# A convolution channel block handed from TensorE to ScalarE and GpSimd, six modulation tiles moved, and expert tiles in another order of buffers

## The chip, the cores and the metric

The kernel runs on one core of a Trainium2 chip, as one program in fp32. The metric is the device time of that core in microseconds. A core has five engines that take instructions from queues of their own: TensorE (PE, with its weight loads shown as PEld), VectorE (DVE), ScalarE (ACT), GpSimd (POOL) and SyncE (SP), which here starts the weight transfers. Engines wait for each other through semaphores.

## The reference, cut to what matters

The input is 256 tokens of width 1024. A first block of two layers is followed by a second block of two layers with other mixers. Of the first block:

```
for layer in range(2):
    h = rms_norm(x, attn_norm_g[layer])
    q, k_c, v_c, k_s, v_s, k_w, v_w, g_logit, u = split(h @ w_in[layer])
    attn = nsa_attention(...)                 # compressed, selected and window branches, 8 heads
    conv = conformer_conv(u, conv_w, conv_b, ln_g, ln_b)
    x = x + concat([attn, conv]) @ w_out[layer]
    h = rms_norm(x, ffn_norm_g[layer])
    x = x + (swiglu(h) if layer == 0 else moe_swiglu(h, router, ...))   # 8 experts, top 2

def conformer_conv(u, ...):
    a, g = split(u); h = a * sigmoid(g)
    y = depthwise_conv(h, 31 taps, causal) + conv_b     # 512 channels
    return silu(layer_norm(y))
```

The second block uses modulation vectors, which are `c @ w_ada` and `c_ctx @ w_ada`; its first mixer also projects a context of 256 tokens (`ctx`), after an RMS norm and modulation of its own.

## The kernel before

All weights come in tiles of 1 MB through `ring`, six slots in SBUF, in an order written out in one list (`stream`, L575 and on); SP starts a load as soon as the slot's last user has let go (`load`, L745). The order of instructions on every engine is written by hand. What an engine does in the front of an attention layer (projections, compression, norms, rotary embedding) follows the table FRONT (L57): "u0" to "u3" are the convolution's input, "kv" the compressed keys and values, "q0", "q1", "s0", "s1", "g" further projections, "ada" a modulation tile. The 48 modulation tiles (`ada_tiles`, L917) are spread over both layers' fronts, over the attention batches (MODS_BESIDE, one tile after each of the twelve) and the last six over the router's stage. Eight tiles make a group, which `turn_mod` (L942) transposes. It is four matmuls that wait for ACT's copy of the row.

The convolution's 512 channels stand as four blocks of 128 partitions. DVE computes three of them, one multiply-and-add of 128x256 for each tap (`taps`, L2819), placed after the items of FRONT by the table TAPS_AFTER and after the first attention batches. It computes them in `bigc` from the padded input in `big`. The fourth block (TENSOR_CHANNEL) is done by PE: ACT makes 31 diagonal matrices of 128x128 (`make_diagonals`, L2001) in the items kv and q0, into the buffers `biasb` and `xc`, and PE multiplies the padded input by each, eight after the first scores, eight after the window branch's key transposes, and fifteen before the first batch's output (`multiply_taps`, L1572). ACT copies that sum out of PSUM (L1918).

In the attention, batch i's scores come from PE, DVE and ACT do the softmax, PE transposes the probabilities, and DVE copies these transposes to `probT` (L2299) before PE makes the output. PE's transposes, its scores and its modulation tiles stand in one queue in order.

In layer 1, the router's stage picks two experts a token. Each expert then has 46 weight tiles: gate and up tiles in two parts (L1293; in the first part 1 MB each, in the second 768 KB) and 14 down tiles (L1310, L1319). For these, ten slots are used: the ring's six, then `xc`, `biasb` and the two halves of `prob`, numbered 6 to 9 (`moe_place`, L615). A slot is taken by tile m modulo ten. The token rows are scattered to a table in HBM and gathered back for the experts by POOL (L828, L832); the gather for experts 1 to 7 runs while expert 0 is computed. When the experts are done, SP loads `ctx` to `xc`. ACT takes its squares (`context_stats`, L1975, which writes to the second half of `prob` and waits for slot 9), DVE makes a scaled identity, PE turns the context with it (L1329), and DVE puts the result into the first half of `prob` (`take_context`, waits for slot 8). After that PE projects it with x's first weights (L982), while the last expert's rows go out, come back and are added to x by DVE (L2691).

Of the kernel before, what the change touches and what calls it, by code (L numbers as in the profile page):

```python
# [20 lines left out]
ALU = mybir.AluOpType  # L21
# [3 lines left out]
P = 128  # L25
# [10 lines left out]
TENSOR_CHANNEL = 3  # L36
TAPS_AT_ONCE = 8
# [13 lines left out]
MODS_BESIDE = 12  # L51
MODS_ROUTER = 6
# [203 lines left out]
def build(nc, a, out):  # L256
    ctx = ExitStack()
    with ctx:
# [22 lines left out]
        conv_diagonal = sem("conv_diagonal")  # L281
        conv_multiplied = sem("conv_multiplied")
# [264 lines left out]
        diagonals = [biasb[:, P * k:P * k + P] for k in range(16)] + [xc[:, P * k:P * k + P] for k in range(TAPS - 16)]  # L547
# [27 lines left out]
        for l in range(2):  # L575
# [10 lines left out]
            for _ in range(MODS_BESIDE):  # L586
                stream.append(("tile",) + ada_tile(*next(mods)))
            stream += [("tile",) + row_tile(w_out[l], t) for t in range(4)]
            if l == 0:
                stream.append(("ffn", W["ffn_w_gate"][0], W["ffn_w_up"][0], 0, W["ffn_w_down"][0], FF1 // COLW))  # L590
            else:
                stream += [("tile",) + ada_tile(*n) for n in mods] + [("moe",)]
# [215 lines left out]
        def _(pool):  # L808
# [7 lines left out]
            pool.sem_inc(slot_free[7], 1)  # L816
            pool.sem_inc(y_free, 1)
            cleared = 16 * (NE * CAP // P)
# [4 lines left out]
            pool.wait_ge(slots_written, cleared)  # L823
            pool.wait_ge(rows_wanted, 1)
# [70 lines left out]
        def _(pe):  # L895
# [21 lines left out]
            def ada_tiles(count, last=False):  # L917


                for _ in range(count):  # L920
                    at_slot = slot_free[pos["tile"] % SLOTS]
# [14 lines left out]
                    if part == KC // 2 - 1:  # L936
                        ins.then_inc(mod_filled, 1)
                        mark_used(at_slot if last else tile_used)
                    else:
                        ins.then_inc(at_slot if last else tile_used, 1)  # L940
# [62 lines left out]
            def attention(batches, layer1=False, mods=0, beside=None, conv=None, behind_sums=False, meanwhile=None,  # L1003
# [105 lines left out]
                for i in range(last + 1):  # L1109
# [11 lines left out]
                    if i < mods:  # L1121
                        ada_tiles(1)
# [20 lines left out]
            def project_out(src, res, conv=False, beside=None, begun=False):  # L1143
# [5 lines left out]
                for q in range(1, QT) if begun else range(QT):  # L1149
                    for t in range(4):  # L1150
# [9 lines left out]
                        if q:  # L1160
                            ins.then_inc(tile_used, 1)
# [406 lines left out]
            for l in range(2):  # L1568
                fresh = xv
                taps_at = [0]  # L1570

                def multiply_taps():  # L1572

                    if taps_at[0] == 0:
                        pe.wait_ge(conv_padded, l + 1)
                    for k in range(taps_at[0], min(TAPS, taps_at[0] + TAPS_AT_ONCE)):
                        pe.wait_ge(conv_diagonal, l * TAPS + k + 1)
                        ins = pe.matmul(po[:, S:2 * S], diagonals[k], padded[:, TENSOR_CHANNEL, k:k + S],
                                        start=(k == 0), stop=(k == TAPS - 1), skip_group_check=True)
                        ins.then_inc(conv_multiplied, 1)  # L1580
                    taps_at[0] += TAPS_AT_ONCE

                def rest_of_taps(part):
                    if part == 0:
                        multiply_taps()
                    else:
                        pe.wait_ge(conv_taken, l + 1)

                def window_keys():
                    multiply_taps()  # L1590
# [133 lines left out]
                def conv_sums(i):  # L1724
                    if i == 0:
                        multiply_taps()
                        multiply_taps()
# [14 lines left out]
                attention(first_batches(), mods=MODS_BESIDE, conv=conv_sums, meanwhile=rest_of_taps, late_keys=window_keys)  # L1742
                pe.wait_ge(mixed_attn, due("mixed_attn"))
                project_out(hTv, xv, conv=True)
                if l == 1:
                    pe.sem_inc(slot_free[SLOTS], 1)
                if l == 0:
                    ffn(hTv, FF1 // COLW, xv)
                else:
                    t, filled, uses, emptied = bank()  # L1750
                    pe.wait_ge(emptied, uses)
                    ada_tiles(2, last=True)
                    for q in range(QT):
                        if q:
                            turn_tokens(xv, q)
                            ada_tiles(1, last=True)
# [7 lines left out]
                    ada_tiles(2, last=True)  # L1764
# [10 lines left out]
                    ada_tiles(MODS_ROUTER - 5, last=True)  # L1775
                    turn_mod(48 // (KC // 2) - 1).then_inc(ada_done, 1)
                    pe.sem_inc(tile_used, MODS_ROUTER)
# [18 lines left out]
        def _(act):  # L1796
# [6 lines left out]
            def norm_stats(src, between=None, added=False):  # L1803
                act.activation(scrap[:, :], scrap[:, :], ACT.Sqrt)
                for q in range(QT):
# [6 lines left out]
                    act.activation(prob[:, 2048 + q * D:2048 + q * D + D], src[:, q, :], ACT.Square,  # L1812
# [49 lines left out]
            def exps(batches, mods_beside=0, conv=None):  # L1862
# [40 lines left out]
                for i, b in enumerate(batches):  # L1903
# [11 lines left out]
                    if conv is not None and i == 0:  # L1915
                        o = COL["conv_b"] + CC * conv + TENSOR_CHANNEL
                        act.wait_ge(conv_multiplied, (conv + 1) * TAPS)
                        act.activation(y[:, TENSOR_CHANNEL, :], po[:, S:2 * S], ACT.Identity, bias=colA[:, o:o + 1])\  # L1918
                           .then_inc(conv_taken, 1)
                    if i < mods_beside:  # L1920
                        mod_rows(1)
# [75 lines left out]
            for l in range(2):  # L1997
# [3 lines left out]
                def make_diagonals(first, last):  # L2001

                    if l and first == 0:
                        act.wait_ge(conv_multiplied, TAPS)
                    for k in range(first, last):
                        act.activation(diagonals[k], ident, ACT.Copy,
# [1256 lines left out]
```

## Time and profile before

| | |
|---|---|
| timed runs, median (lowest, highest) | 2716.68 us (2713.44, 2718.12) |
| profiled execution, its own time | 2712.24 us |
| its span, mean granted PE clock | 2710.4 us, 0.99 |
| busy: PE, DVE, ACT, POOL | 97%, 44%, 16%, 4% |
| HBM traffic over the span | 236 GB/s |

The profile shows one execution. Times in it are from the span's start: the front of layer 0 is at 50 to 103 us, its attention begins at 103, layer 1's front and attention are at 480 to 571 and 571 to 641, the router's stage is at 671 to 692, the experts run from 692.6 to 1568.5, and the second block follows. A busy PE is not PE at its peak.

### The profile page before, as it was taken

To read this page: it belongs to the slowest core of one execution; us is meant where nothing else is said; L and a number is where in the kernel's file an instruction comes from. 1 tells how busy PE (TensorE), PEld (TensorE's weight loads), DVE (VectorE), ACT (ScalarE), POOL (GpSimd) and SP (SyncE) were. 2 spreads that over 40 slices of the span, in tenths; PEclk is the share of its full clock that TensorE was granted. 3 is DMA by queue.
4 is the path that set the end of the run, shared out by engine and by line. 5 is a ranking of instruction groups with operands and counts; after the bars stand their busy time and mean duration, and the time that the engine had idled before them with its cause. 6 is when DMAs were issued, how large, how long until landed. Compare 5 with 4: busy or idle time off the path is not lost.

```text
span 2710.4 us, 48469 instructions
## 1 busy us (share of the span) xinstructions
PE 2623.0 (97%) x20545; PEld 1720.8 (63%) x20545; DVE 1181.6 (44%) x2850; ACT 447.1 (16%) x1058; POOL 109.0 (4%) x142
## 2 busy tenths in 40 slices
PE   7899999989899999999999999999989999999998
PEld 6659984765344343343443477599458967876993
DVE  5745675664110110110101156466666665344675
ACT  2231000223011010110110113310041001132000
POOL 1000000000100000000000010100010000040001
PEclk9989999999999999999999999999999999999999
DMA  7546555865999999999999957245405553231552
GB/s 222 197 145 217 175 168 181 265 213 192 346 419 419 418 416 411 410 419 411 409 419 408 418 173 119 60 157 171 172 31 171 169 173 125 78 94 63 180 166 91
DMA packets 237951, 642.98 MB, mean 237 GB/s; under 512 B 19769, under 2 KB 153281, under 8 KB 206896
## 3 DMA queue, kind: packets, MB, share of 16 engines
q1 hardware_dynamic: 230320, 618.02, 61.5%
q0 software_dynamic: 6752, 20.51, 3.3%
q8 instruction: 164, 2.69, 0.4%
q10 hardware_dynamic: 672, 1.41, 0.1%
q14 instruction: 43, 0.35, 0.0%
HBM read 626.82 MB, written 13.08 MB: 236 GB/s over the span
## 4 chain that ended last, share of the span: by engine, by line
PE 89%; DVE 7%; DMA 2%; issue 1%; ACT 0%; POOL 0%; DVEq 0%; ACTq 0%; POOLq 0%; SPq 0%
PE pacc L1219 14%; PE pacc L1293 11%; PE pt L982 9%; PE pacc L1310 7%; PE pt L1293 7%; PE pt L1219 6%; PE pacc L1257 6%; PE pacc L1158 4%; PE pada L1319 4%; PE po L1293 3%; PE pt L1257 3%; PE pt L1196 2%; PE pt L1716 2%; PE pacc L1034 2%; DVE prob L2236 2%; PE pacc L1138 2%
## 5 line engine op out<-in xcount | busy, mean ns | idle before, releaser
L2576 DVE TENSOR_TENSOR gateb<-kT,pt 128x512 f32<-128x512 f32 (+1 forms) x32 | 19.9, 621 | 531.3 <-PE pt L1293 530.6
L1293 PE MATMUL pacc<-ring,bigc 128*32 128x512 f32 (+1 forms) x1920 | 188.9, 550 | 1.1 <-DVEq L2567 1.1
L982 PE MATMUL pt<-ring,hT 128*128 128x256 f32 x832 | 186.0, 383 | 1.9 <-DVEq L2110 1.0
L982 PEld LDWEIGHTS pt<-ring,hT 128*128 128x128 f32 x832 | 157.8, 191 | 28.1 <-issue 5.8
L1219 PE MATMUL pacc<-probT,prob 128*128 128x128 f32 x1440 | 170.6, 275 | 0.0
L1219 PEld LDWEIGHTS pacc<-probT,prob 128*128 128x128 f32 x1440 | 165.6, 192 | 0.0
L1310 PE MATMUL pacc<-ring,bigc 128*32 128x512 f32 x1280 | 154.2, 592 | 0.0
L1293 PEld LDWEIGHTS pacc<-ring,bigc 128*32 128x32 f32 x1920 | 75.4, 110 | 110.6 <-issue 108.2
L1293 PE MATMUL pt<-ring,bigc 128*32 128x512 f32 (+1 forms) x1280 | 141.0, 551 | 4.0 <-DMA ring<-in_moe_w_up 4.0
L1257 PE MATMUL pacc<-prob,chunks 128*128 128x512 f32 x282 | 136.3, 592 | 0.0
L2362 DVE TENSOR_TENSOR prob<-ring 128x512 f32<-128x512 f32 x86 | 59.5, 692 | 153.7 <-PE pacc L1219 107.0
L1886 ACT ACTIVATE prob<-prob,den 128x256 f32<-128x256 f32 (+3 forms) x192 | 99.1, 517 | 126.1 <-DVEq L2264 122.0
L2592 DVE COPY work<-pada 32x512 f32<-32x512 f32 x16 | 11.0, 689 | 220.3 <-PE pada L1319 220.1
L1310 PEld LDWEIGHTS pacc<-ring,bigc 128*32 128x32 f32 x1280 | 50.3, 110 | 85.4 <-issue 83.9
L1293 PEld LDWEIGHTS pt<-ring,bigc 128*32 128x32 f32 x1280 | 50.0, 110 | 78.9 <-issue 72.2
L982 PE MATMUL pt<-ring,prob 128*128 128x256 f32 x448 | 98.2, 379 | 1.0 <-DVEq L2528 1.0
L1963 ACT ACTIVATE kT<-pacc 128x512 f32<-128x512 f32 (+1 forms) x48 | 26.2, 545 | 441.5 <-PE pacc L1293 441.5
L1257 PEld LDWEIGHTS pacc<-prob,chunks 128*128 128x128 f32 x282 | 53.6, 190 | 67.5 <-issue 67.0
L982 PEld LDWEIGHTS pt<-ring,prob 128*128 128x128 f32 x448 | 84.7, 190 | 12.5 <-issue 1.1
L1219 PE MATMUL pacc<-hT,ring 128*128 128x128 f32 x736 | 89.7, 275 | 0.0
L1219 PEld LDWEIGHTS pacc<-hT,ring 128*128 128x128 f32 x736 | 85.9, 192 | 0.0
L1158 PE MATMUL pacc<-ring,hT 128*128 128x512 f32 x192 | 83.9, 593 | 1.8 <-DVEq L2348 1.8
(468 smaller groups left out, 4294.5 us busy)
## 6 DMA issues: line engine op xcount, KB each, us to landing
ring<-in_moe_w_down SPq DMA_DIRECT2D x80, 1024.0 KB, 17.1
ring<-in_w_gate_up SPq DMA_DIRECT2D x66, 1024.0 KB, 5.1
ring<-in_w_ada SPq DMA_DIRECT2D x48, 1024.0 KB, 5.4
ring<-in_moe_w_gate SPq DMA_DIRECT2D x48, 1024.0 KB, 7.9
ring<-in_moe_w_up SPq DMA_DIRECT2D x48, 1024.0 KB, 19.3
ring<-in_w_down SPq DMA_DIRECT2D x33, 1024.0 KB, 4.9
ring<-in_moe_w_gate SPq DMA_DIRECT2D x32, 768.0 KB, 15.3
ring<-in_moe_w_up SPq DMA_DIRECT2D x32, 768.0 KB, 13.0
```

Of the source, the lines that this page charges most:

```text
L982: ins = pe.matmul(t[:, q * 256:q * 256 + n], src[:, k, q * P:q * P + P], w[:, k, 0:n], start=(k == 0), stop=(k == KC - 1))
L1034: ins = pe.matmul(pacc[:, o:o + b.nk], qTv[base:base + HD, qc, b.qt * P:b.qt * P + P], attention_view(b, j), start=True, stop=True)
L1138: ins = pe.matmul(pacc[:, h * 512:h * 512 + 512], src[:, 2 * t + k, 0:P], w[:, k, h * 512:h * 512 + 512], start=(t == k == 0), stop=(t == ...
L1158: ins = pe.matmul(pacc[:, o:o + 512], src[:, kc, q * P:q * P + P], w[:, k, h * 512:h * 512 + 512], start=(kc == 0), stop=(kc == KC - 1))
L1196: ins = pe.matmul(pt[cc][:, j * S + lo:j * S + lo + P], tiles[j][:, k, cc * P:cc * P + P], half(k, q), start=(k == 0), stop=(k == KC - 1))
L1219: ins = pe.matmul(bank_[:, o:o + P], left(k), right(k), start=(k == 0), stop=(k == 3))
L1257: ins = pe.matmul(down_bank[m][:, 0:512], left[m], right[m], start=(g == 0), stop=(g == groups - 1), skip_group_check=True)
L1293: ins = pe.matmul(into[32 * j:32 * j + 32, 0:w].rearrange("p (t n) -> p t n", n=2 * 32), hcurv[:, kc, 32 * g:32 * g + 32], strip_columns(t ...
L1310: ins = pe.matmul(down_main[32 * j:32 * j + 32, :], actT[:, 2 * t + k, 32 * g:32 * g + 32], w[:, k, 512 * h:512 * h + 512], start=(t == k ...
L1319: ins = pe.matmul(down_rest[32 * j:32 * j + 32, :], actT[:, 2 * t + k, 32 * g:32 * g + 32], w[:, k, 512:1024], start=(t == 0), stop=last, ...
L1886: act.activation(prob[:, o:o + b.nk], prob[:, o:o + b.nk], ACT.Exp, scale=-1.0, bias=den[:, 8 + (i % 4) * 4 + j:9 + (i % 4) * 4 + j], accu ...
L2362: go(ve.tensor_tensor(s1, a21, a22, ALU.add))
```

## The change

Three things are changed together.

- The fourth channel block of the convolution (now LAST_CHANNEL) leaves PE. ACT makes 31 products of 128x256, tap by input, at the same two items kv and q0, in eight groups of four taps. POOL adds the groups up in `xc`, in six adds of 128x1024 and one of 128x768, folds the sum with one add of 128x512 and one of 128x256, and writes the block's row of `bigc`. From the fifth group on ACT waits for POOL to have emptied the buffer.
- The last six modulation tiles move from the router's stage into layer 1's attention: after batches 0, 2, 4, ... two tiles are done instead of one. The router's stage keeps the last `turn_mod` alone.
- Expert tiles take their slots in the order 6, 7, 0, 1, 8, 9, 2, 3, 4, 5. Slots 6 and 7 (`xc`, `biasb`) are given free by POOL after layer 1's convolution sums, 0 and 1 by the last two modulation tiles, 8 and 9 (`prob`) by PE at the attention's end, and 2 to 5 by the output projection's four tiles. The squares of the norm before the feed-forward part go to `work`, which is why `prob` need not wait for them.

```diff
-TENSOR_CHANNEL = 3
-TAPS_AT_ONCE = 8
+LAST_CHANNEL = 3
+TAPS_AT_ONCE = 4
-MODS_BESIDE = 12
-MODS_ROUTER = 6
+MODS_BESIDE = ((1,) * 12, (2, 1) * 6)
+MOE_ORDER = (6, 7, 0, 1, 8, 9, 2, 3, 4, 5)
...
-            i = m % MOE_SLOTS
+            i = MOE_ORDER[m % MOE_SLOTS]
...
+            def add_taps(l):
+                for g in range(1, PRODUCT_GROUPS):
+                    n = min(TAPS_AT_ONCE, TAPS - TAPS_AT_ONCE * g) * S
+                    pool.wait_ge(conv_product, l * TAPS + min(TAPS, TAPS_AT_ONCE * (g + 1)))
+                    if g > 1:
+                        pool.wait_ge(conv_added, l * (PRODUCT_GROUPS + 1) + g - 1)
+                    pool.tensor_tensor(tap_sums[:, 0:n], tap_sums[:, 0:n], tap_products[g % 3][:, 0:n], ALU.add)\
+                        .then_inc(conv_added, 1)
...
+            add_taps(1)
+            for i in (6, 7):
+                pool.sem_inc(slot_free[i], 1)
...
-                def multiply_taps():
...
-                        ins = pe.matmul(po[:, S:2 * S], diagonals[k], padded[:, TENSOR_CHANNEL, k:k + S],
-                                        start=(k == 0), stop=(k == TAPS - 1), skip_group_check=True)
...
-                    ada_tiles(2, last=True)
+                    turn_mod(48 // (KC // 2) - 1).then_inc(ada_done, 1)
...
-                        act.activation(diagonals[k], ident, ACT.Copy,
-                                       scale=convv[:, TENSOR_CHANNEL, l * TAPS + k:l * TAPS + k + 1]).then_inc(conv_diagonal, 1)
+                        if n == 0 and g > 3:
+                            act.wait_ge(conv_added, l * (PRODUCT_GROUPS + 1) + g - 3)
...
+                            act.activation(into[:, n * S:n * S + S], src, ACT.Copy, scale=wk).then_inc(conv_product, 1)
```

On PE, at the start of layer 0's attention, these rows stand before (`big` is the padded input, `biasb` and `xc` hold the diagonals, `po` is a PSUM bank):

```order
-L1034 MATMUL pacc<-kT,qT 128x128 x4
-L1578 MATMUL po<-big,biasb 128x256 x8
-L953 MATMUL pt<-const,big 128x128 x2
-L1034 MATMUL pacc<-kT,qT 128x128 x4
-L1578 MATMUL po<-big,biasb 128x256 x8
-L953 MATMUL pt<-const,prob 15x128 x4
-L1034 MATMUL pacc<-kcT,qT 128x15 x4
-L946 MATMUL pada<-const,modrow 128x4x2 x2
-L931 MATMUL pada<-ring,cond 32x256 x8
-L1578 MATMUL po<-big,xc 128x256 x15
```

and these now:

```order
+L1063 MATMUL pacc<-kT,qT 128x128 x4
+L982 MATMUL pt<-const,big 128x128 x2
+L1063 MATMUL pacc<-kT,qT 128x128 x4
+L982 MATMUL pt<-const,prob 15x128 x4
+L1063 MATMUL pacc<-kcT,qT 128x15 x4
+L975 MATMUL pada<-const,modrow 128x4x2 x2
+L960 MATMUL pada<-ring,cond 32x256 x8
+L1104 MATMUL po<-const 128x256
```

The 31 rows of L1578 are gone, and nothing stands in their place; layer 1 differs likewise, with a second modulation tile after every other batch.

On POOL these rows stand now ahead of `slot_rows<-kT`, which before came right behind `posi<-in_positions` (the same nine rows stand behind `slot_rows<-kT` once more, for layer 1):

```order
+L828 TENSOR_TENSOR xc<-xc,biasb 128x1024 x2
+L828 TENSOR_TENSOR xc<-xc 128x1024
+L828 TENSOR_TENSOR xc<-xc,biasb 128x1024 x2
+L828 TENSOR_TENSOR xc<-xc 128x1024
+L828 TENSOR_TENSOR xc<-xc,biasb 128x768
+L831 TENSOR_TENSOR xc<-xc 128x512
+L834 TENSOR_TENSOR bigc<-xc 128x256
+L844 DMA slot_rows<-kT 128x1024 x6
```

Before, POOL had no arithmetic until the second block.

On SP, the end of the expert loop and what follows it, before, with the waits:

```order
L797 DMA ring<-in_moe_w_down 128x2048
L797 ISA [waits slot_free4]
L797 DMA ring<-in_moe_w_down 128x2048
L797 ISA [waits slot_free5]
L797 DMA ring<-in_moe_w_down 128x2048
L797 ISA [waits slot_free0]
L797 DMA ring<-in_moe_w_down 128x2048
L797 ISA [waits slot_free1]
L797 DMA ring<-in_moe_w_down 128x2048
L799 DMA xc<-in_ctx 128x2x1024 [waits slot_free6]
```

and now:

```order
L800 ISA [waits slot_free6]
L800 DMA xc<-in_moe_w_down 128x2048
L800 ISA [waits slot_free7]
L800 DMA biasb<-in_moe_w_down 128x2048
L800 ISA [waits slot_free2]
L800 DMA ring<-in_moe_w_down 128x2048
L800 ISA [waits slot_free3]
L800 DMA ring<-in_moe_w_down 128x2048
L800 ISA [waits slot_free8]
L800 DMA prob<-in_moe_w_down 128x2048
L800 ISA [waits slot_free9]
L800 DMA prob<-in_moe_w_down 128x2048
```

The last six tiles of an expert, and of the last expert too, lie now in `xc`, `biasb`, two ring slots and the two halves of `prob`, where before they lay in the ring alone; `ctx` goes to `xc`.

## Rows read from the trace of the kernel before

**Rows 1.** The page's chain that ended last, shares by engine

```profile
PE 89%; DVE 7%; DMA 2%; issue 1%; ACT 0%; POOL 0%; DVEq 0%; ACTq 0%; POOLq 0%; SPq 0%
```

**Rows 2.** Timeline of VectorE, layer 0's front: start, us, engine line op, count [idle before]

```profile
66.60 0.69 DVE L2868 TENSOR_TENSOR big<-pt,gain 128x512 f32<-128x512 f32 x1
...
69.61 6.42 DVE L2830 SCALAR_TENSOR_TENSOR bigc<-big,convw,bigc 128x256 f32<-128x256 f32 x16 [0.26 <-DVE prob L2883]
...
76.53 0.69 DVE L2868 TENSOR_TENSOR big<-pt,gain 128x512 f32<-128x512 f32 x1 [0.50 <-ACT work L2030]
```

**Rows 3.** Timeline of TensorE in the same stretch

```profile
89.56 0.63 PE L1674 MATMUL pt<-const,prob 128*128 128x32 f32 x4 [1.64 <-DVEq L2110]
```

**Rows 4.** Timeline of VectorE, layer 1's front

```profile
532.70 0.69 DVE L2868 TENSOR_TENSOR big<-pt,gain 128x512 f32<-128x512 f32 x1 [0.33 <-ACT work L2030]
...
545.49 0.69 DVE L2868 TENSOR_TENSOR big<-pt,gain 128x512 f32<-128x512 f32 x1 [1.37 <-ACT work L2030]
```

**Rows 5.** GpSimd's groups: busy us, mean ns of one | idle

```profile
L877 POOL TENSOR_TENSOR work<-work 128x1024 f32<-128x1024 f32 x1 | 2.4, 2360 | 259.8 <-DVEq L3233 259.8
...
L889 POOL TENSOR_TENSOR gateb<-gateb,work 128x512 f32<-128x512 f32 x1 | 1.7, 1712 | 0.0
```

**Rows 6.** Timeline of GpSimd, second block

```profile
1706.63 2.00 POOL L871 TENSOR_TENSOR biasb<-biasb,const 128x1024 f32<-128x1024 f32 x1 [1.77 <-DMA biasb<-skew_scratch]
```

**Rows 7.** Timeline of VectorE at the same time

```profile
1706.68 1.97 DVE L2259 TENSOR_TENSOR den<-sink,den 128x4 f32<-128x4 f32 x1
```

**Rows 8.** The one line L2259: min, median, max

```profile
L2259 DVE TENSOR_TENSOR den<-sink,den x16: 161/163/1971, 1663.1 to 1998.7; 128x4 f32<-128x4 f32 x16
```

**Rows 9.** ScalarE's groups

```profile
L1820 ACT ACTIVATE bigc<-bigc 128x256 f32<-128x256 f32 x2 | 0.8, 417 | 0.0
```

**Rows 10.** Timeline of VectorE, start of layer 0's attention

```profile
109.73 0.42 DVE L2976 COPY kT<-pt 128x256 f32<-128x256 f32 x1 [2.44 <-PE pt L953]
...
126.41 0.69 DVE L2299 COPY probT<-pt 128x512 f32<-128x512 f32 x1 [5.46 <-PE pt L953]
```

**Rows 11.** Timeline of VectorE, start of layer 1's attention

```profile
577.93 0.42 DVE L2976 COPY kT<-pt 128x256 f32<-128x256 f32 x1 [2.41 <-PE pt L953]
...
583.41 0.68 DVE L2299 COPY probT<-pt 15x512 f32<-15x512 f32 x1 [2.18 <-PE pt L953]
...
594.07 0.69 DVE L2299 COPY probT<-pt 128x512 f32<-128x512 f32 x1 [7.41 <-PE pt L953]
```

**Rows 12.** Timeline of TensorE, layer 1's attention: one modulation tile, one wait

```profile
594.60 1.07 PE L931 MATMUL pada<-ring,cond 128*32 128x256 f32 x16
...
617.09 0.70 PE L1075 MATMUL po<-const 128*128 128x256 f32 x2 [1.61 <-DVEq L2340]
```

**Rows 13.** Timeline of TensorE, expert 0

```profile
692.58 15.66 PE L1293 MATMUL pacc<-ring,bigc 128*32 128x512 f32 x144 [1.10 <-DVEq L2567]
...
730.86 2.36 PE L1293 MATMUL pt<-ring,bigc 128*32 128x512 f32 x16 [2.02 <-DMA ring<-in_moe_w_up]
...
742.15 3.83 PE L1293 MATMUL pacc<-xc,bigc 128*32 128x384 f32 x24 [2.48 <-DMA xc<-in_moe_w_gate]
...
759.32 1.50 PE L1293 MATMUL pt<-ring,bigc 128*32 128x384 f32 x16
```

**Rows 14.** Timeline of SyncE's queue, first expert loads

```profile
672.36 13.34 SPq L797 DMA_DIRECT2D ring<-in_moe_w_gate  x6
```

**Rows 15.** Stretches of expert 0: busy by engine, PEclk, DMA share, GB/s

```profile
702.50:712.50 10.00, 10.00 (x100) 3.73 (x96) 0.00 (x0) 0.60 (x1) 3.00 (x4) 1.00 1.01 424
...
722.50:732.50 10.00, 7.98 (x76) 2.63 (x72) 0.00 (x0) 0.00 (x0) 0.00 (x0) 0.99 1.02 267
```

**Rows 16.** Timeline of ScalarE, end of the experts

```profile
1562.71 1.28 ACT L1979 ACT_TABLE_LOAD   x1 [36.04 <-DMA xc<-in_ctx]
```

**Rows 17.** Timeline of TensorE, end of the experts

```profile
1568.65 3.83 PE L1329 MATMUL pacc<-turner,xc 128*128 128x128 f32 x32
...
1573.47 20.96 PE L982 MATMUL pt<-ring,prob 128*128 128x256 f32 x96 [0.98 <-DVEq L2528]
```

More of the change, by code:

```diff
@@ L546, in build @@
         turned_in = prob[:, 0:2 * P]
-        diagonals = [biasb[:, P * k:P * k + P] for k in range(16)] + [xc[:, P * k:P * k + P] for k in range(TAPS - 16)]
+        tap_sums = xc[:, 0:TAPS_AT_ONCE * S]
+        tap_products = [xc[:, TAPS_AT_ONCE * S:2 * TAPS_AT_ONCE * S]] + \
+                       [biasb[:, TAPS_AT_ONCE * S * i:TAPS_AT_ONCE * S * (i + 1)] for i in range(2)]
         glog = small[:, 0:QT * 24].rearrange("p (t n) -> p t n", t=QT)
@@ L585, in build @@
                     stream.append(("tile",) + col_tile(w_in[l], *IN_TILE[item]))
-            for _ in range(MODS_BESIDE):
+            for _ in range(sum(MODS_BESIDE[l])):
                 stream.append(("tile",) + ada_tile(*next(mods)))
@@ L591, in build @@
             else:
-                stream += [("tile",) + ada_tile(*n) for n in mods] + [("moe",)]
+                stream.append(("moe",))
         stream += [("tile",) + col_tile(W["swa_w_qkv_2"][0], 256 * j) for j in QKV_TILES[0]]
@@ L915, in _, with user_of, ada_tiles @@
             ada_at = [0]
-            def ada_tiles(count, last=False):
+            def user_of(n):
+                return slot_free[n % SLOTS] if pre_moe - SLOTS <= n < pre_moe else tile_used
+            def ada_tiles(count):
                 for _ in range(count):
-                    at_slot = slot_free[pos["tile"] % SLOTS]
+                    used = user_of(pos["tile"])
                     group, part = divmod(ada_at[0], KC // 2)
@@ L937, in ada_tiles @@
                         ins.then_inc(mod_filled, 1)
-                        mark_used(at_slot if last else tile_used)
+                        mark_used(used)
                     else:
-                        ins.then_inc(at_slot if last else tile_used, 1)
+                        ins.then_inc(used, 1)
             def turn_mod(n):
@@ L1001, in behind, with attention @@
                 return ins
-            def attention(batches, layer1=False, mods=0, beside=None, conv=None, behind_sums=False, meanwhile=None,
+            def attention(batches, layer1=False, mods=(), beside=None, conv=None, behind_sums=False, meanwhile=None,
                           out_of=None, late_keys=None):
@@ L1801, in _, with norm_stats @@
                 act.dma_start(dst, src).then_inc(rows_loaded, 16)
-            def norm_stats(src, between=None, added=False):
+            def norm_stats(src, between=None, added=False, aside=prob[:, 2048:4096]):
                 act.activation(scrap[:, :], scrap[:, :], ACT.Sqrt)
@@ L1914, in exps @@
                         act.sem_inc(probT_odd, 1)
[L1915 to L1921, printed above, removed]
+                    if mods_beside:
+                        mod_rows(mods_beside[i])
                     if conv is not None and i == CONV_SUMS[0] + 2:
@@ L2054, in _ @@
                 ins.then_inc(mixed_conv, 1)
-                norm_stats(xv)
+                norm_stats(xv, aside=work[:, :])
                 if l == 0:
```

80 lines of the change are left out of this document (37 added, 43 removed).

## The prediction

> **What bounds the kernel now.** I read the chain that ended last first. PE carries 89% of it, VectorE 7%, DMA 2%, GpSimd and ScalarE nothing [rows 1]. So a change of this kind is worth what it does in the few stretches where PE waits, and those I read as timelines, one by one.
>
> In the fronts PE and VectorE go in step. Both have the convolution's or the projections' work to do without a pause: VectorE's taps run in blocks (sixteen in 6.42 us, 0.40 us each), and between 57 and 89 us it stands still for 0.26 and 0.50 us only [rows 2]. PE has two banks for projections and gets one back when VectorE has emptied it, so it waits for VectorE, the last time for 1.64 us before "gt" [rows 3]. In layer 1 VectorE has 0.33 and 1.37 us of idle at the same places [rows 4]. What makes VectorE later by more than these idle times makes the front longer.
>
> At the start of both attentions it is the other way round. VectorE waits for PE's transposes of the window keys (2.44 us) and of the second batch's probabilities (5.46 us) [rows 10], in layer 1 for 2.41, 2.18 and 7.41 us [rows 11], and what PE does meanwhile are mostly the 31 convolution products.
>
> In expert 0 PE waits for weights: 2.02 us at 730.86, 2.48 us at 742.15, and behind the second it runs slower (24 products in 3.83 us) [rows 13]. The first expert load is issued at 672.36 [rows 14]. DMA is full from then on, and the rate that it moves is 267 GB/s at 722 to 732 us [rows 15], where the token rows are gathered.
>
> At the experts' end ScalarE starts the context's squares at 1562.71, when the context has landed [rows 16], and PE turns the context at 1568.65, right behind its last expert product [rows 17].
>
> **The change part by part.** *GpSimd's sums against VectorE's taps.* GpSimd has an add of 128x1024 at 2.36 us [rows 5]. Per layer it gets six, and by size one of 1.77 (three quarters), 1.18 (half) and 0.59 us (a quarter): 14.16 + 3.54 = 17.7 us in nine instructions. They run between 57 and about 90 us, beside the taps. Does this cost VectorE anything? Where GpSimd's L871 ran for 2.00 us from 1706.63 [rows 6], VectorE's L2259, two inputs from SBUF, started at 1706.68 and took 1.97 us [rows 7]; its median is 0.163 us [rows 8]. It ended with GpSimd's instruction. The reverse is seen too: GpSimd's half add took 1.71 us in one case [rows 5], half of 2.36 is 1.18. So an add and a VectorE instruction with two SBUF inputs keep each other out, and a tap (padded input and running sum) is one. The evacuations of PSUM have one.
>
> The Trainium skill says this as a rule ("SBUF — State Buffer", section Who interferes with whom): a VectorE instruction with two SBUF inputs contends with a GpSimd instruction that reads SBUF, and the one that comes second blocks fully. This case's trace agrees, with the 1.97 us above. By a rule that the two engines never meet, the sum below would lose its largest term.
>
> The trace does not show who wins in a queue of taps, so two bounds. Lower: each of the nine adds gets in only where VectorE leaves the shared inputs, at an evacuation, and hides under it and its gap, some 0.83 us on average (0.69 and 0.26 us are such rows [rows 2]): 17.7 − 9 × 0.83 = 10.2 us a layer. Upper: add and tap alternate, and only the first add hides under the evacuations of "kv": 17.7 − 2.36 = 15.3. Off go the idle times, 0.76 us in layer 0 [rows 2] and 1.70 in layer 1 [rows 4]: 9.4 to 14.5 and 8.5 to 13.6. Together 17.9 to 28.1 us; I take the middle, **+23.0**. If GpSimd were let in only where VectorE idles anyway, the sums would end late in the attention and cost nothing; below nothing it cannot go, since no VectorE work is taken away. ScalarE's part, 31 products instead of 31 diagonals, is 31 × 0.417 [rows 9] = 12.9 us in a stretch where it has little else.
>
> *The 31 products leave PE.* Layer 0: VectorE's waits for PE of 2.44 and 5.46 us shrink to the transposes that stay, about 0.4 us: **−7.5**, with ends −4 and −9 (VectorE's own six taps after the batch become the bound). Layer 1: 2.41 + 2.18 + 7.41 less 0.8 for the transposes that stay = −11.2.
>
> *Six modulation tiles.* Each is 1.07 us of PE [rows 12], pitch about 1.0. The first falls into the gap just made. Five more and a turn of a group (four matmuls, 0.6) are 5.6 us; the turn has to wait for ScalarE's copy behind a batch's exponentials, for which I put the one long wait of that stretch, 1.61 us [rows 12]: 7.2. PE has such waits to fill, in which I let 2.2 us disappear: +5.0. Emptier batches at the start may bring PE's lower clock for a few microseconds, +2.7. So −11.2 + 5.0 + 2.7 = **−3.5** for layer 1's attention, with ends −8 and +1. In the router's stage the tiles lay beside the chain of norm, logits and gates; leaving them out is worth **0** (−1 to +2.5, the second if PE, idle there, comes to the first products at the lower clock).
>
> *Expert loads.* From 692.58 to 759.32 PE takes 66.74 us for 16 tiles of 1 MB and 8 of 768 KB. Six of the first take 15.66 us [rows 13], 2.61 each, so all would take 16 × 2.61 + 8 × 1.96 = 57.4: 9.3 us are waiting and slow clock. Loads that begin at the attention's end, some 30 us before 672.36, fill all ten slots by 692. During the gather DMA brings about (424 − 267) GB/s less for 30 us, some 4.7 MB; ten tiles stand against that: **−9.3** (−10 to −5).
>
> *The experts' end.* The last tile of the last expert lies now in the second half of `prob`, which the context's squares write. ScalarE, which could start at 1562.71, starts behind PE's last product, at about 1568.6: 5.9 us later. Behind these squares on its queue stands the copy of the last expert's rows, with its way out, back and into x; and PE's turn of the context, 4 us behind the start, comes at 1572.6 instead of 1568.65. PE stands idle for these 4 us and has little before it to be warm for the projection. Before it waits 0.98 us there [rows 17]. I take **+7.5**, 5.9 and 1.6 for the clock, ends +4 and +9.
>
> *Sum.* 23.0 − 7.5 − 3.5 + 0 − 9.3 + 7.5 = +10.2 us. On the profiled execution's own 2712.24 us that is 2722.4; this execution lies 4.4 us under the median of the timed runs, so on that scale I say 2716.68 + 10.2 = **2726.9 us**.
>
> **Rivals.** *The lock costs nothing.* The adds slip into VectorE's waits, or the front has slack that I don't see. For it: VectorE is 44% busy over the whole span. Against it: not in these 32 us, and the 1.97 us. Then −12.8: 2703.9, faster. This also is what follows if the end's wait alone is real.
>
> *The lock costs half,* because GpSimd's adds reach into VectorE's norm work or only some collide: +11.5 instead of 23.0, sum −1.3, about 2715, no change.
>
> *Full alternation and slow clock.* At 28.1 us, with PE waiting in short pieces and running at its lower level in the fronts (24 products in 3.83 us is such a piece), +5 for that, and attention gains at −4 and 0: 28.1 + 5 − 4 − 0 − 9.3 + 7.5 = +27.3: 2744.
>
> *The early loads don't help.* The gather takes as much as ten tiles can cover, and the waits only come some tiles later: the 9.3 us stay, +19.5, 2736. Against it: 4.7 MB is less than ten tiles.
>
> **How the numbers follow.** A measurement of this kernel tells 0.2%, 5.4 us, from no change. The forecast has 0.45, its own range 2720 to 2735 (0.42 slower, 0.03 the same). No lock 0.22, faster. Half a lock 0.18: 0.05 faster, 0.13 the same. Alternation with slow clock 0.08 and no help from early loads 0.07, both slower. Faster 0.27, same 0.16, slower 0.57. The range from 2703 to 2743 leaves out about half of the first rival and half of the third.
>
> **What would show it.** Right: VectorE's taps in the fronts of up to 2.8 us, or pauses of about 2.4 between taps, opposite GpSimd's adds; the first scores later by 9 to 14 us in both layers; the second batch's probabilities copied without a long wait for PE; no wait for weights in expert 0; ScalarE's squares of the context behind PE's last product. Wrong would be taps at 0.40 us pitch beside adds of 2.36 us, or adds that wait until the attention and take 0.5 us more of VectorE in all; the sign would then be the other.

## The result

The changed kernel is slower by about a quarter of a per cent. Thirteen timed runs of each kernel, on the same chips, have medians of 2720.7 us (2717.8 to 2725.2) for the changed one and 2711.7 us (2708.2 to 2719.5) for the one before; the ratio is 1.0027, with a 95% interval of 1.0017 to 1.0038, which is +7.3 us (4.6 to 10.3) on 2711.7. The forecast was +10.2 us and 2726.9 us.

The two profiled executions differ by 10.0 us of span (2720.4 against 2710.4). Cut at eight points that both programs have (the first scores of each attention, the first products of each output projection and of the experts, expert 0's first product with an up tile of its second part, the turn and the projection of the context), they differ like this:

| stretch | before | after | difference | predicted |
|---|---|---|---|---|
| start to first scores, layer 0 | 102.97 | 118.60 | +15.6 | +12 (half of 23.0) |
| its attention, to the output projection | 80.54 | 68.68 | −11.9 | −7.5 |
| feed-forward part, layer 1's front | 387.73 | 398.94 | +11.2 | +11 (the other half) |
| layer 1's attention | 69.94 | 65.45 | −4.5 | −3.5 |
| output projection, router's stage | 51.40 | 54.75 | +3.4 | 0 |
| expert 0 to its second part's up tiles | 66.74 | 57.51 | −9.2 | −9.3 |
| experts to the turn of the context | 809.33 | 813.40 | +4.1 | the next two |
| turn to projection of the context | 4.82 | 5.98 | +1.2 | together +7.5 |
| the rest | 1136.93 | 1137.09 | +0.2 | 0 |

**Layer 0's front.** These are VectorE's rows of the changed kernel (start, us, engine, line, operation, count, idle time before); they answer to [rows 2].

```profile
56.81 5.12 DVE L2858 TENSOR_TENSOR bigc<-bigc,colC 128x240 f32<-128x240 f32 x2
61.96 0.42 DVE L2852 COPY bigc<-pt 64x256 f32<-64x256 f32 x1
...
65.09 12.48 DVE L2833 SCALAR_TENSOR_TENSOR bigc<-big,convw,bigc 128x256 f32<-128x256 f32 x9
77.49 0.81 DVE L2830 TENSOR_SCALAR bigc<-big,convw,colA 128x256 f32<-128x256 f32 x1
...
79.52 0.69 DVE L2871 TENSOR_TENSOR big<-pt,gain 128x512 f32<-128x512 f32 x1
...
82.95 6.42 DVE L2833 SCALAR_TENSOR_TENSOR bigc<-big,convw,bigc 128x256 f32<-128x256 f32 x16 [0.26 <-DVE prob L2886]
92.16 0.69 DVE L2871 TENSOR_TENSOR big<-pt,gain 128x512 f32<-128x512 f32 x1 [2.78 <-ACT work L2038]
```

And GpSimd's at the same time:

```profile
56.70 2.35 POOL L828 TENSOR_TENSOR xc<-xc,biasb 128x1024 f32<-128x1024 f32 x1 [45.35 <-ACT biasb L2015]
59.20 2.38 POOL L828 TENSOR_TENSOR xc<-xc,biasb 128x1024 f32<-128x1024 f32 x1 [0.15 <-POOL xc L828]
...
66.32 5.14 POOL L828 TENSOR_TENSOR xc<-xc,biasb 128x1024 f32<-128x1024 f32 x2 [2.22 <-ACT biasb L2015]
71.61 2.34 POOL L828 TENSOR_TENSOR xc<-xc 128x1024 f32<-128x1024 f32 x1
...
77.37 0.79 POOL L834 TENSOR_TENSOR bigc<-xc 128x256 f32<-128x256 f32 x1
```

Two adds of VectorE (L2858) take 5.12 us where GpSimd's first two adds run. Nine taps take 12.48 us: taken one by one in the trace, the first four follow each other at 0.40 us, and the other five are held for 2.58, 2.56, 2.56, 2.02 and 1.48 us, each until 0.3 us behind the end of one of GpSimd's adds. As soon as GpSimd has ended, sixteen taps take 6.42 us again, the 0.40 us of [rows 2]. Here GpSimd is hardly slowed (5.14 us for two adds, 2.34 for one). So in this row the two take turns, one add, one tap. VectorE's copies from PSUM (L2852) take 0.42 us beside the third add. The evacuation of q0 comes at 79.52 instead of 66.60. PE waits for VectorE for 14.27 us in one piece, where the longest such wait of this front was 1.64 us [rows 3]:

```profile
80.41 1.94 PE L1654 MATMUL pt<-ring,bigc 128*32 128x128 f32 x32 [14.27 <-DVEq L2113]
82.28 9.21 PE L1011 MATMUL pt<-ring,hT 128*128 128x256 f32 x32
...
105.18 0.63 PE L1683 MATMUL pt<-const,prob 128*128 128x32 f32 x4 [1.64 <-DVEq L2113]
...
118.60 0.62 PE L1063 MATMUL pacc<-kcT,qT 64*128 64x15 f32 x8 [0.67 <-DVEq L2918]
```

Behind that wait PE is slower. Its granted clock, 1.00 (2.4 GHz) at 66 to 85 us before, is 0.50 (1.2 GHz) at 70 to 80 us, while PE stands idle, and 0.68 on the mean of 80 to 90. The 32 products of q1 take 9.21 us at 82.28. In the kernel before they took:

```profile
68.72 7.14 PE L982 MATMUL pt<-ring,hT 128*128 128x256 f32 x32
```

**Layer 1's front.** Again taps are held beside adds, two in 4.12 us and four in 6.37; the evacuation of q1 is 14.1 us later than in [rows 4], of which it brought 3.8 along from layer 0. Here GpSimd is held too.

```profile
535.04 5.24 DVE L2833 SCALAR_TENSOR_TENSOR bigc<-big,convw,bigc 128x256 f32<-128x256 f32 x13
540.31 0.69 DVE L2871 TENSOR_TENSOR big<-pt,gain 128x512 f32<-128x512 f32 x1
541.15 4.12 DVE L2833 SCALAR_TENSOR_TENSOR bigc<-big,convw,bigc 128x256 f32<-128x256 f32 x2
...
545.62 6.37 DVE L2833 SCALAR_TENSOR_TENSOR bigc<-big,convw,bigc 128x256 f32<-128x256 f32 x4
...
559.59 0.68 DVE L2871 TENSOR_TENSOR big<-pt,gain 128x512 f32<-128x512 f32 x1
```

```profile
538.11 6.89 POOL L828 TENSOR_TENSOR xc<-xc,biasb 128x1024 f32<-128x1024 f32 x2 [3.56 <-ACT biasb L2015]
545.14 2.35 POOL L828 TENSOR_TENSOR xc<-xc 128x1024 f32<-128x1024 f32 x1
```

Of the 6.89 us the first add has 4.40. Five taps that start behind it pass at 0.40 us each, and it ends 2.2 us behind the start of the evacuation at 540.31. Only from there on do the two take turns. The kernel with the convolution alone shows the same (4.41 us). What decides which of the two gets in first is not shown.

**The attentions' starts.** VectorE's long waits for PE, 2.44 and 5.46 us in [rows 10], are gone: the window keys are copied after 0.24 us and the second batch's probabilities with no wait at all.

```profile
123.15 0.42 DVE L2979 COPY kT<-pt 128x256 f32<-128x256 f32 x1 [0.24 <-DVE den L2239]
...
134.61 0.69 DVE L2302 COPY probT<-pt 128x512 f32<-128x512 f32 x1
```

In layer 1 the extra modulation tiles stand two together (32 matmuls, 1.93 us), and the turn of a group waits 3.04 us for ScalarE's copy, for which the prediction had put 1.61 us [rows 12].

```profile
604.19 1.93 PE L960 MATMUL pada<-ring,cond 128*32 128x256 f32 x32
...
625.33 0.67 PE L975 MATMUL pada<-const,modrow 128*128 128x8 f32 x4 [3.04 <-ACT modrow L1850]
```

**Expert 0.** The first ten tiles are asked for from 646.42 on, 60 us ahead of the first product. DMA is nearly idle at 686 to 706 (76 GB/s, share 0.19; the columns are those of [rows 15]), and the only wait for weights is 0.28 us, where [rows 13] had 2.02 and 2.48 (and the trace one of 1.96 between them).

```profile
686.00:706.00 20.00, 14.52 (x70) 13.91 (x68) 8.97 (x38) 3.55 (x4) 3.96 (x4) 0.54 0.19 76
```

```profile
706.42 2.78 PE L1322 MATMUL pacc<-xc,bigc 128*32 128x512 f32 x24 [1.10 <-DVEq L2570]
...
742.96 1.92 PE L1322 MATMUL pt<-prob,bigc 128*32 128x512 f32 x16 [0.28 <-DMA prob<-in_moe_w_up]
...
763.93 1.47 PE L1322 MATMUL pt<-prob,bigc 128*32 128x384 f32 x16
```

**The experts' end.** ScalarE's squares start at 1573.29, behind PE's last product, and PE waits 4.22 us for the scaled identity; in [rows 16] ScalarE started at 1562.71, some 6 us ahead of it.

```profile
1573.29 1.28 ACT L1977 ACT_TABLE_LOAD   x1 [42.02 <-PEq L1400]
```

```profile
1572.07 1.04 PE L1348 MATMUL pada<-prob,bigc 128*32 128x512 f32 x8
1577.33 5.47 PE L1358 MATMUL pacc<-turner,xc 128*128 128x128 f32 x32 [4.22 <-DVE turner L2518]
1583.31 16.86 PE L1011 MATMUL pt<-ring,prob 128*128 128x256 f32 x77 [0.51 <-DVEq L2531]
```

### The profile page after: what moved, and what is told of

Read it like the earlier page. It is cut to its first block, busy times and chain, and to the rows that moved or that the text cites. A ratio compares the mean times of both kernels' runs of the same rounds, so it can differ in the third digit from the quotient of the medians.

```text
span 2720.4 us, 48246 instructions
## 1 busy us (share of the span) xinstructions
PE 2605.7 (96%) x20421; PEld 1648.6 (61%) x20421; DVE 1207.2 (44%) x2850; ACT 453.5 (17%) x1056; POOL 147.8 (5%) x160
## 4 chain that ended last, share of the span: by engine, by line
PE 57%; issue 20%; PEld 10%; DVE 9%; DMA 1%; ACT 1%; PEldq 0%; POOL 0%; DVEq 0%; ACTq 0%; POOLq 0%; SPq 0%
PE pacc L1248 14%; PE pt L1011 9%; PE pt L1248 6%; PE pacc L1286 6%; PEld pacc L1322 3%; PE pt L1286 3%; DVE bigc L2833 3%; PE pacc L1187 3%; PEld pt L1322 2%; PE pt L1225 2%; PEld pacc L1339 2%; PE pacc L1063 2%; PE pt L1725 2%; DVE prob L2239 2%; PE pacc L1167 2%
## 5 line engine op out<-in xcount | busy, mean ns | idle before, releaser
L1322 PE MATMUL pacc<-ring,bigc 128*32 128x384 f32 (+1 forms) x1920 | 181.2, 528 | 0.0
L1322 PEld LDWEIGHTS pacc<-ring,bigc 128*32 128x32 f32 x1920 | 63.1, 110 | 113.9 <-issue 113.9
L1339 PE MATMUL pacc<-ring,bigc 128*32 128x512 f32 x1024 | 121.6, 592 | 0.0
L1322 PE MATMUL pt<-ring,bigc 128*32 128x384 f32 (+1 forms) x1024 | 108.0, 539 | 0.0
L2833 DVE SCALAR_TENSOR_TENSOR bigc<-big,convw,bigc 128x256 f32<-128x256 f32 x180 | 90.3, 572 | 3.4 <-DVE prob L2886 0.5
L1339 PEld LDWEIGHTS pacc<-ring,bigc 128*32 128x32 f32 x1024 | 33.3, 110 | 74.9 <-issue 74.9
```

The costliest lines, as they stand in the source:

```text
L1322: ins = pe.matmul(into[32 * j:32 * j + 32, 0:w].rearrange("p (t n) -> p t n", n=2 * 32), hcurv[:, kc, 32 * g:32 * g + 32], strip_columns(t ...
L1339: ins = pe.matmul(down_main[32 * j:32 * j + 32, :], actT[:, 2 * t + k, 32 * g:32 * g + 32], w[:, k, 512 * h:512 * h + 512], start=(t == k ...
L2833: go(ve.scalar_tensor_tensor(out=y[:, cc, :], in0=src, scalar=wk, in1=y[:, cc, :], op0=ALU.mult, op1=ALU.add))
```

## The experiments

Every kernel was timed in five rounds beside the kernel before, in three sets in which that kernel's medians were 2712.2, 2714.7 and 2712.1 us; kernels of different sets, and the changed kernel, are therefore compared by their ratios to it. The stretches of their profiled executions, cut at the same points, in us:

| kernel | front 0 | att. 0 | FFN, front 1 | att. 1 | router | expert 0 | experts | turn | ratio to before (95%) |
|---|---|---|---|---|---|---|---|---|---|
| before | 102.97 | 80.54 | 387.73 | 69.94 | 51.40 | 66.74 | 809.33 | 4.82 | |
| changed | 118.60 | 68.68 | 398.94 | 65.45 | 54.75 | 57.51 | 813.40 | 5.98 | 1.0027 (1.0017 to 1.0038) |
| tiles only | 101.02 | 75.45 | 389.95 | 78.45 | 51.07 | 58.67 | 813.41 | 6.53 | 1.0012 (1.0002 to 1.0022) |
| convolution only | 117.06 | 68.20 | 399.10 | 59.52 | 53.11 | 66.68 | 809.34 | 4.81 | 1.0027 (1.0017 to 1.0037) |
| changed, tail in ring | 118.55 | 68.66 | 398.91 | 65.44 | 54.77 | 57.99 | 809.32 | 4.81 | 1.0013 (1.0002 to 1.0024) |
| tiles only, tail in ring | 100.84 | 79.16 | 389.68 | 78.30 | 50.99 | 58.02 | 809.32 | 4.95 | 0.9992 (0.9981 to 1.0003) |
| four early tiles | 99.83 | 75.59 | 390.08 | 68.73 | 52.95 | 60.01 | 809.46 | 4.82 | 0.9969 (0.9960 to 0.9978) |
| changed, tail, taps in PSUM without kv's | 118.76 | 71.78 | 399.99 | 71.84 | 50.89 | 57.83 | 809.32 | 4.87 | 1.0023 (1.0014 to 1.0032) |
| four early tiles, conv. off PE, taps in PSUM without kv's | 118.43 | 68.14 | 400.18 | 63.45 | 51.33 | 59.17 | 809.36 | 4.82 | 0.9991 (0.9977 to 1.0005) |
| changed, tail, taps in PSUM with kv's | 107.11 | 68.93 | 389.93 | 71.97 | 50.97 | 58.41 | 809.32 | 4.81 | 0.9964 (0.9951 to 0.9977) |
| four early tiles, conv. off PE, taps in PSUM with kv's | 108.79 | 71.69 | 392.35 | 63.61 | 49.66 | 60.74 | 809.33 | 4.82 | 0.9923 (0.9910 to 0.9936) |

**Tiles only.** The kernel before with the second and third part of the change.

```diff
+MODS_BESIDE = ((1,) * 12, (2, 1) * 6)
+MOE_ORDER = (6, 7, 0, 1, 8, 9, 2, 3, 4, 5)
...
+                    for i in (6, 7, 8, 9):
+                        pe.sem_inc(slot_free[i], 1)
```

> The kernel before with the second and third part of the change alone: six modulation tiles in layer 1's attention, expert tiles in the new order of buffers; the convolution's fourth block stays on PE. Theory (the terms add up): expert 0 -9.2 us, layer 1's attention +4.3 for the five tiles that find no gap, router's stage +3.4 since PE is left without work there and comes to the projections at its lower clock, experts' end +5.3: about +4 us on before, first expert product about 7 to 8 us later, no wait for weights in expert 0. Rival (the slow router's stage comes from the emptied attention, not from the tiles that left it): the router's stage is as long as before, sum about 0.

2715.3 us median, +3.3 us by the ratio. Expert 0 gives 8.1 us, the end costs 4.1 + 1.7. The extra tiles cost 8.5 us in layer 1's attention, twice what the theory said. With the convolution still on PE there may be no gap to take the first of them, which is argued and not shown; the mean granted clock there fell from 0.95 to 0.91. The router's stage is not longer (51.07 against 51.40), so that its +3.4 in the changed kernel does not come from the leaving tiles alone. The rival has that point, and the theory's sum came out right by errors that cancel.

**Convolution only.**

```diff
-                    multiply_taps()
...
+            add_taps(0)
...
+            add_taps(1)
```

> The kernel before with the convolution part alone: ScalarE's products and GpSimd's sums, modulation tiles and expert tiles as before. Theory (adds and taps keep each other out): taps beside adds take up to 2.8 us each, first scores of layer 0 later by 16, of layer 1's front by 11 more; both attentions' starts give back 7.4 and about 9; sum +8 to +12 us. Rival (the fronts got longer for another reason, the modulation tiles or the ScalarE products): fronts of the old length, sum -16.

2719.1 us median, +7.3 us by the ratio, just under the theory's +8 to +12. The fronts are longer by 14.1 and 11.4 us, as in the changed kernel and with the modulation tiles as before, so the convolution part alone makes them so; the attentions are shorter by 12.3 and 10.4.

**The last six tiles of an expert in the ring.**

```diff
-            i = MOE_ORDER[m % MOE_SLOTS]
+            i = MOE_ORDER[m % MOE_SLOTS] if m < 4 * MOE_SLOTS else m % MOE_SLOTS
```

> The changed kernel, but tiles 40 to 45 of each expert take the ring's six slots instead of xc, biasb, two ring slots and prob, so that slot 9 is free long before the last product. Theory (the squares of the context wait for the last tile's buffer): ScalarE's squares start as soon as the context has landed, PE's turn of the context follows the last product within 0.2 us, and the time is 5 us less than the changed kernel's. Rival (the copy of the last rows, not the squares, sets the end): no gain.

2716.0 us median, 3.8 us under the changed kernel by the ratios, whose intervals overlap; the profiles say 5.3 us for this place, and their rows are clear. The squares start at 1565.82, when the context has landed, and the turn follows PE's last product without a wait. The columns "experts" and "turn" are back at the values of before.

```profile
1565.82 1.28 ACT L1977 ACT_TABLE_LOAD   x1 [34.17 <-DMA xc<-in_ctx]
```

```profile
1572.46 1.04 PE L1348 MATMUL pada<-ring,bigc 128*32 128x512 f32 x8
1573.64 3.83 PE L1358 MATMUL pacc<-turner,xc 128*128 128x128 f32 x32
1578.45 20.96 PE L1011 MATMUL pt<-ring,prob 128*128 128x256 f32 x96 [0.98 <-DVEq L2531]
```

**Both: tiles only, tail in the ring.**

```diff
+MODS_BESIDE = ((1,) * 12, (2, 1) * 6)
+            i = MOE_ORDER[m % MOE_SLOTS] if m < 4 * MOE_SLOTS else m % MOE_SLOTS
```

> The kernel before with modulation tiles and expert tiles moved as in the change, the convolution on PE as before, and tiles 40 to 45 of each expert in the ring. Theory: the sum of the first kernel of this set less the 5.3 us at the end: about -1 to -2 us on before. Rival (the early loads are worth more or less than the sum says): outside of -5 to +2.

2709.9 us, −2.2 us by the ratio with an interval that reaches no change: what expert 0 gains, the moved modulation tiles take.

**Four early tiles.** The convolution and the modulation tiles are as before; SyncE asks for the first four tiles of expert 0 ahead of the six modulation tiles.

```diff
+MOE_ORDER = (6, 7, 8, 9, 0, 1, 2, 3, 4, 5)
...
+                elif item[0] == "early":
+                    for m in range(EARLY_TILES):
+                        load_moe(0, m)
```

> The kernel before (convolution on PE, six modulation tiles in the router's stage) with one part of the idea alone: the first four tiles of an expert go to xc, biasb and prob, are asked for by SyncE ahead of the six modulation tiles, from the attention's end on, and tiles 40 to 45 take the ring. Theory (what counts is that ten tiles are there when expert 0 begins; four loaded early take 10 us off the 25 that ten need, the modulation tiles need not move): no wait for weights in expert 0, first expert product at 692 as before, -9 us on before. Rival (only an idle DMA queue before expert 0, as with all ten early, gives the lead that the gather eats): waits at 735 to 745 remain, -3 to -5.

2704.9 us, −8.4 us by the ratio, and faster than both kernels. The waits for weights are not all gone, 2.7 us of them stay (before it were 6.5):

```profile
729.77 2.14 PE L1305 MATMUL pacc<-ring,bigc 128*32 128x384 f32 x24 [1.18 <-DMA ring<-in_moe_w_gate]
732.42 6.01 PE L1305 MATMUL pacc<-ring,bigc 128*32 128x384 f32 x72 [0.51 <-DMA ring<-in_moe_w_gate]
...
743.30 4.08 PE L1305 MATMUL pacc<-prob,bigc 128*32 128x384 f32 x48 [0.99 <-DMA prob<-in_moe_w_gate]
```

Expert 0's stretch gives 6.7 us. The theory was right on the time and wrong on "no wait", where the rival was right; where the other 1.7 us of the 8.4 come from, one profile cannot say, since the stretches ahead, with the same program as before, differ by more.

**Taps with one input from SBUF, but not kv's.** VectorE's running sums lie in PSUM during the items u3 to cmp1.

```diff
+                            spare = pacc[:, cc * S:cc * S + S]
+                            go(ve.scalar_tensor_tensor(out=spare if psum else y[:, cc, :], in0=src, scalar=wk,
+                                                       in1=spare if in_psum.get(cc) else y[:, cc, :],
+                                                       op0=ALU.mult, op1=ALU.add))
```

> The changed kernel with tiles 40 to 45 in the ring, and VectorE's taps of the items u3 to cmp1 keep their running sum in PSUM (768 columns of pacc), so that each has one input from SBUF. Same work, GpSimd's adds as they were. Theory (an add and a VectorE instruction with two inputs from SBUF keep each other out, with one they do not): taps at 0.40 to 0.45 us beside adds of 2.36; only the four adds L2858 of kv are still held, up to 2.4 us each; first scores of layer 0 at 104 to 109 instead of 118.6, layer 1's front 7 to 10 shorter; 17 to 24 us less than 2716. Rival (VectorE is held by any GpSimd add, or ScalarE's products hold it): first scores stay at 118.

2721.1 us (1.0023 of before), no gain. The trace says why, and it is neither theory nor rival: in this kernel the taps of kv, which stand in a branch of their own, still read `bigc`, and they are the ones beside the adds:

```profile
66.86 11.68 DVE L2835 SCALAR_TENSOR_TENSOR bigc<-big,convw,bigc 128x256 f32<-128x256 f32 x7
```

The taps that did move to PSUM came after GpSimd had ended. The same edit, on a kernel with four early tiles and the convolution off PE, missed likewise:

> The convolution on ScalarE and GpSimd with the running sums of VectorE in PSUM, four expert tiles early, modulation tiles in the router's stage as before, tiles 40 to 45 in the ring. Theory (the parts add up): convolution part +7 without the lock's some 20, so -13 to -17, and -9 for expert 0: -22 to -26 on before. Rival (what the attention gains is lost where PE, with pauses now, runs at its lower clock): -12 to -16.

It took 2711.7 us (0.9991 of before, 0.9977 to 1.0005).

**Taps with one input from SBUF, kv's too.**

```diff
                         take_keys_values()
-                        taps(more)
+                        taps(more, psum=True)
```

> As the kernel with running sums in PSUM, and now the taps of the item kv, those that stand beside GpSimd's adds and were left out there (nine in 11.68 us), keep theirs in PSUM too. Theory (one input from SBUF, no mutual exclusion): those nine taps take 3.7 us, GpSimd's adds stay at 2.36; the two adds of L2862 in front of them are still held (5.1 us for two); first scores of layer 0 at 105 to 111 instead of 118.6, layer 1's front shorter by 6 to 10; 14 to 22 us less than 2716. Rival (VectorE is held by any GpSimd add): the nine taps stay at 11 to 12 us and the time at 2716 to 2721.

2700.6 us. The nine taps take 3.62 us, 0.40 each, the last six of them beside the first of two adds that take 4.86:

```profile
57.64 5.08 DVE L2864 TENSOR_TENSOR bigc<-bigc,colC 128x240 f32<-128x240 f32 x2
...
65.88 3.62 DVE L2837 SCALAR_TENSOR_TENSOR pacc<-big,convw,pacc 128x256 f32<-128x256 f32 x9
```

```profile
67.15 4.86 POOL L828 TENSOR_TENSOR xc<-xc,biasb 128x1024 f32<-128x1024 f32 x2 [2.25 <-ACT biasb L2015]
72.15 2.35 POOL L828 TENSOR_TENSOR xc<-xc 128x1024 f32<-128x1024 f32 x1
```

Against the kernel whose kv taps still read `bigc`, only the place of kv's running sums has changed, which are a tap's second input and its result. ScalarE's products are the same, so they do not hold the taps either. The two L2864, with both inputs in SBUF, are still held for 5.08 us. Front 0 falls from 118.76 to 107.11 and layer 1's stretch from 399.99 to 389.93. That the result's place makes the difference is unlikely: in the changed kernel the copies L2852 write to SBUF beside an add in 0.42 us.

Layer 1's attention is 6.5 us longer than in the changed kernel with the tail in the ring (71.97 against 65.44), with the same rows of PE, a mean granted clock of 0.79 against 0.90, and half the clock at 566 to 586:

```profile
566.00:576.00 10.00, 6.61 (x54) 4.37 (x58) 7.78 (x49) 7.57 (x28) 0.00 (x0) 0.54 0.32 122
576.00:586.00 10.00, 10.00 (x72) 5.67 (x66) 3.78 (x26) 2.53 (x14) 0.00 (x0) 0.50 0.65 211
```

The shorter front is not the reason, since the kernel without kv's taps in PSUM, whose front is as long as the changed kernel's, has 71.84 and 0.79 there. All four kernels with running sums in PSUM have a longer attention in layer 1 (63.45 and 63.61 against 59.52 with the modulation tiles as before). Why PE's clock falls in them is not shown. By the ratios this kernel is 16 us under the one without kv's, and 13 under the changed kernel with the tail in the ring, just less than the theory's 14 to 22.

**All of it.**

```diff
+MOE_ORDER = (6, 7, 8, 9, 0, 1, 2, 3, 4, 5)
+            add_taps(1)
+                        taps(more, psum=True)
```

> The same edit on the kernel with four early expert tiles and modulation tiles as before. Theory: 14 to 22 us less than that kernel's 2711.7, so 2690 to 2698, and less than 2705 of the kernel with four early tiles and the convolution on PE. Rival (VectorE is held by any GpSimd add): 2708 to 2714.

2690.6 us, 0.9923 of before (0.9910 to 0.9936), which is −21 us and within the theory's 2690 to 2698: the fastest of all, with the convolution off PE as in the change, modulation tiles where they were, and no wait for the last tile's buffer.

## Why the prediction was right or wrong

*The direction and its cause were right.* GpSimd's adds hold VectorE's taps, and the fronts get longer by it. The term for that was 23.0 us. The lock itself measured 23.6: 13.3 in layer 0, where the evacuation of q0 came 12.9 us later although the front had started 0.4 earlier, and 10.3 in layer 1 (14.1 less the 3.8 brought along). That the middle of the two bounds came so near is in part luck. In layer 0 the upper picture held, add and tap in turns. In layer 1 both did: one add came in at an evacuation, and after it they took turns. The prediction's idle times left out three short ones of VectorE between 57 and 89 us (0.26, 0.18 and 0.17), which would have lowered its bounds a little. That the place of the running sum makes the lock is shown by the two kernels that differ in it.

The Trainium skill ("SBUF — State Buffer", Who interferes with whom) has a rule with two sides: a VectorE instruction with two SBUF inputs contends with a GpSimd instruction that reads SBUF, and one with at most one, outside VectorE's 2-port modes, does not. For the taps this case agrees on both: up to 2.58 us with two, 0.40 with one. To count inputs is not enough for every instruction: the tensor_scalar at 77.49, with one tensor from SBUF, took 0.81 us beside GpSimd's last add and 0.41 in the kernel before. No run here shows why.

*The step that failed is the scale.* "On that scale I say 2716.68 + 10.2": the median of three runs of the kernel before was taken as its time. It lies 5.0 us above the median of thirteen, 2711.7, and the profiled execution's 2712.24, which the sum was worked against, was the better number. Of the 6.2 us by which 2726.9 misses 2720.7, 5.0 are this step.

*In the sum, the step that failed is PE's clock.* The prediction gave a lower clock 2.7 us in layer 1's attention and 1.6 at the end, for which it showed no row, and put it at nothing in the fronts and in the router's stage, where only a rival and the end of a range had it. The fronts lost 3.6 us beyond the lock: 2.7 in layer 0, where q1's products took 9.21 us instead of 7.14, and 0.9 in layer 1 behind q1, at a mean granted clock of 0.91 instead of 1.00. The router's stage took 3.4 us more, at 0.81 instead of 0.97.

*That the sum still agrees with the profiles, 10.2 against 10.0, is luck.* The terms miss by: the fronts +4.3 (23.0 forecast, 27.3 measured with the clock), layer 0's attention −4.4, layer 1's attention −1.0, the router's stage +3.4, expert 0 +0.1, the end −2.3 (+5.2: 4.1 to the turn, which had been worked out as 3.95, and 1.2 more to the projection; the 5.9 us of the last rows' copy, which the sum had taken, did not reach the path). The timed runs say +7.3 us, with 10.2 just inside the interval.

*Layer 0's attention* gained 7.4 us at its start, as forecast, and 4.4 more behind it. The second part is mostly not the change's: four kernels with the same program up to there took 80.5, 75.5, 79.2 and 75.6 us for the attention, at mean granted clocks of 0.85, 0.91, 0.87 and 0.91, so the profiled execution of before was at the long end. The three kernels with the convolution off PE and the taps as they were took 68.2 to 68.7, at 0.80. The effect is then −7 to −12, and one profile of before does not give it closer.

*The router's stage*: the forecast named PE's lower clock there with +2.5 as the end of its range and put 0. The changed kernel has it: the mean granted clock of the stage is 0.81, where it was 0.97. But the same program took 51.07 us in the kernel with the tiles alone, and 50.97 in the kernel with kv's taps in PSUM, both at 0.90. PE's turn of the tokens shows it, 3.79 us in the changed kernel and 2.05 in that with the tiles alone, after the same idle time:

```profile
684.62 3.79 PE L990 MATMUL pacc<-turner,x 128*128 128x128 f32 x16 [0.81 <-DVE turner L2140]
...
699.08 6.24 PE L1371 MATMUL pt<-kT,x 128*128 128x96 f32 x32 [1.96 <-DVEq L2113]
```

```profile
677.80 2.05 PE L964 MATMUL pacc<-turner,x 128*128 128x128 f32 x16 [0.78 <-DVE turner L2132]
...
688.91 5.93 PE L1345 MATMUL pt<-kT,x 128*128 128x96 f32 x32 [1.97 <-DVEq L2105]
```

What decides when the clock falls was not settled. It did not depend on the engine's work in this stage alone.

*Expert 0* was right to 0.1 us in its size. Its reason is weaker than stated: four tiles asked for early gave 6.7 of the 9.2 us, left 2.7 us of waits, and cost the attention nothing. DMA need not be idle for 20 us before.

*The end* was right in its mechanism: with the last tiles in the ring all of it goes (5.3 us in the profile, 3.8 by the ratios).

*Rivals.* "The lock costs nothing" is refuted by the 14.27 us wait. What it would have been worth can be seen, though: the kernel with kv's taps in PSUM, in which most of the lock and the wait at the end are gone, is at 0.9964 of before. "The lock costs half" is refuted by the 23.6 us. "Full alternation and slow clock" had the slow clock in the fronts, at 3.6 us instead of 5, and was wrong on the attentions, which gained 11.9 and 4.5 us instead of 4 and 0. "The early loads don't help" is refuted by the 0.28 us.

## What to carry to other kernels

Before work is given to GpSimd because it is idle, look at what VectorE does at that hour, and count its instructions with two inputs in SBUF: beside GpSimd's adds each of them can pay up to a whole add. Moving the running sum into PSUM took that cost away here and made no tap slower, though layer 1's attention was longer in every kernel that had it. A buffer that is free early is worth an early load, but see who waits for it at the other end, and take the base of an absolute forecast from more than three runs where these spread by 5 us.

## What was not expected of the hardware

One execution differs from the next by more than these terms in stretches where the program is the same: layer 0's attention took 75.5 to 80.5 us in four kernels alike up to there, and was longer where the mean granted clock was lower (0.91 to 0.85). GpSimd does not always win its turn: one add waited about 2 us while five taps passed. And a tap whose running sum lies in PSUM is no slower than one in SBUF, 0.40 us each (nine in 3.62 us, and nine of before in 3.65 at 61.41).
